# Experts' outputs as rows in memory, fetched per token by indirect DMA, in place of scatter products

### Which function is being tuned?

```python
def moe_swiglu(h, router_w, router_b, wg, wu, wd):
    logits = (h @ router_w).astype(jnp.float32) + router_b.astype(jnp.float32)
    top_val, top_idx = lax.top_k(logits, TOP_K)          # TOP_K = 2
    top_w = jax.nn.softmax(top_val, axis=-1)
    gates = jnp.sum(jax.nn.one_hot(top_idx, N_EXPERTS, dtype=jnp.float32) * top_w[..., None], axis=-2)
    out = jnp.zeros_like(h)
    for e in range(N_EXPERTS):
        out = out + gates[..., e:e + 1] * swiglu(h, wg[e], wu[e], wd[e])
    return out
...
    x = x + g2[:, None] * ffn
return rmsnorm(x, final_norm_w)
```

### Which lines change?

The output of round i, already multiplied by `gain`, is stored as rows i*128 to i*128+127 of a table in memory, `expert_rows`. For each token VectorE works out the row numbers of its two choices. After the last round GpSimd fetches them by four indirect DMAs (two per block of 128 tokens), and VectorE adds each to `x` with its gate. Scatter products, the gated selection, the accumulator and the last barrier are gone. The exponential of the gates runs off to one side, and the gates are divided out at the end. The row of the last norm is loaded before the rounds; the output is stored block by block. The 1024 rows that no round need write are filled by a copy of weights, issued in the weights' queue at stage `gate_b`. The diff, cut to its core:

```diff
# SyncE
+                if i == plan.stage["gate_b"][0]:
+                    sp.dma_start(expert_rows[(EXPERTS + 1) * P:, :], moe_down[0, 0:EXPERTS * P, :]
+                                 ).then_inc(sem("rows_moved"), 16)
...
-            sp.wait_ge(sem("x_final"), 2 + TT)
             for t in range(TT):
-                sp.dma_start(out[0, t * P:(t + 1) * P, :], A(0, TT, D)[:, t, :]).then_inc(out_written, 16)
+                sp.wait_ge(sem("x_final"), TT + t + 1)
+                sp.dma_start(out[0, t * P:(t + 1) * P, :], A(ECHOICE + 2 * t * D, D)).then_inc(out_written, 16)
# GpSimd
+            pool.wait_ge(sem("vector2"), 6)
+            pool.wait_ge(sem("scalar2"), 6)
+            for t in range(TT):
+                for j in range(2):
+                    row = rounds[:, 2 + TT * j + t:3 + TT * j + t].bitcast(mybir.dt.uint32)
+                    pool.indirect_dma_start(A(ECHOICE + (2 * t + j) * D, D), None, expert_rows,
+                                            bass.IndirectOffsetOnAxis(ap=row, axis=0)).then_inc(sem(f"chosen{t}"), 16)
# TensorE
-            def scatter(t):
-                for h in range(2):
-                    pe.matmul(ps[:, 6 + h, :], turned[:, t, :], A(EY, D)[:, h * 512:(h + 1) * 512],
-                              start=True, stop=True).then_inc(sem("scattered"), 1)
...
-                        if f == 0:
-                            if kind == 0:
-                                pe.wait_ge(sem("expert_out"), i * 2 + 3)
-                            else:
-                                pe.wait_ge(sem("moe_added"), i * 4 + 3)
-                            scatter(kind)
...
+                pe.wait_ge(sem("expert_out"), i * 2 + 2)
...
-                        for t in range(TT):
-                            pe.transpose(ps[:, 2, t * P:(t + 1) * P], gated[:, t, :], ident)
                         gather(sem("gathered"))
-            pe.wait_ge(sem("expert_out"), n_rounds * 2 + 3)
-            scatter(0)
-            pe.wait_ge(sem("moe_added"), n_rounds * 4 + 3)
-            scatter(1)
-            barrier()
# ScalarE
-                nc.scalar.copy(A(EY, D)[:, 0:512], ps[:, 4, :]).then_inc(sem("expert_out"), 1)
+            def store_output(block, copied):
+                act.wait_ge(sem("expert_out"), copied)
+                act.dma_start(expert_rows[bass.ds(block * P, P), :], A(EY, D)).then_inc(sem("rows_moved"), 16)
...
+            act.wait_ge(sem("rows_moved"), 16)
+            act.dma_start(A(FROW, D), w["final_norm_w_2"].rearrange("(a n) -> a n", a=1).broadcast_to([P, D])
+                          ).then_inc(sem("rows_moved"), 16)
...
-                    if m == 2:
-                        copy_output(i * E_STEPS + plan.steps)
+                    if m == 3:
+                        store_output(i, i * 2 + 2)
...
-                    if m == 36:
-                        act.wait_ge(sem("gathered"), i + 2)
-                        nc.scalar.copy(A(ETURN, TT * P), ps[:, 2, 0:TT * P])
...
+            store_output(n_rounds, n_rounds * 2 + 2)
+            act.wait_ge(sem("rows_moved"), n_rounds * 16 + 48)
+            f(small[:, 630:631], eps, ACT.Sqrt, sem("scalar2"))
# VectorE, ahead of the rounds (row numbers of the two choices)
+            over = A(MO + 64, TT, EXPERTS)
+            ts(over, lg, P + 0.5, ALU.is_gt, 1.0 * (EXPERTS - 1) * P, ALU.mult)
+            tt(over, over, lg, ALU.add)
+            stt(over, rank, -1.0 * P, over, ALU.mult, ALU.add)
+            for j in range(2):
+                tt(pick[j], pick[j], over, ALU.mult)
+                L(V.tensor_reduce(top[j], pick[j], AX.X, ALU.add))
+                ts(top[j], top[j], (EXPERTS + 1.0) * P - 1.0, ALU.add)
+                copy(rounds[:, 2 + TT * j:2 + TT * j + TT], top[j])
# VectorE, in a round
-                V.tensor_copy(A(EY, D)[:, 512:1024], ps[:, 5, :]).then_inc(sem("expert_out"), 1)
-            def add_output(i, t):
+                dve.wait_ge(sem("rows_moved"), moved)
                 for h in range(2):
-                    dve.wait_ge(sem("scattered"), i * 4 + (2 * t + h + 1))
                     sl = slice(h * 512, (h + 1) * 512)
-                    V.tensor_tensor(acc[:, t, sl], acc[:, t, sl], ps[:, 6 + h, :], ALU.add
-                                    ).then_inc(sem("moe_added"), 1)
+                    V.tensor_tensor(A(EY, D)[:, sl], ps[:, 4 + h, :], gain[:, sl], ALU.mult).then_inc(sem("expert_out"), 1)
# VectorE, the end
-            add_output(n_rounds, 0)
-            add_output(n_rounds, 1)
-            barrier()
-            tt(acc[:, 0, :], acc[:, 0, :], gain[:], ALU.mult)
-            tt(acc[:, 1, :], acc[:, 1, :], gain[:], ALU.mult)
-            tt(x[:], x[:], acc, ALU.add, sem("x_final"))
+            for t in range(TT):
+                dve.wait_ge(sem(f"chosen{t}"), 32)
+                for j, weight in enumerate((first, second)):
+                    stt(x[:, t, :], A(ECHOICE + (2 * t + j) * D, D), weight[:, t:t + 1], x[:, t, :], ALU.mult, ALU.add,
+                        sem("x_final") if j else None)
```

More of the change, by code:

```diff
@@ L281 @@
 FH, FT, FP = 2048, 13312, 15360
-XN, EG, EH, ES, ESEL, EGATED, ETURN, EY, MO = 10240, 12288, 13312, 14336, 15360, 15616, 15872, 16128, 17152
+XN, EG, EH, ES, ESEL, EY, MO, FROW, ECHOICE = 10240, 12288, 13312, 14336, 15360, 16128, 17152, 18176, 10240
 DOUT, DQKV, DKB, DGS, WRAW = 0, 2048, 5120, 6144, 7168
@@ L338, in build @@
         small = sb("small", 640)
-        rounds = ctx.enter_context(nc.sbuf_tensor("rounds", [P, 2], mybir.dt.int32))
-        routes = sb("routes", 2, TT, ROUNDS + 1)
+        rounds = ctx.enter_context(nc.sbuf_tensor("rounds", [P, 2 + 2 * TT], mybir.dt.int32))
+        slot_of = sb("slot_of", TT, ROUNDS + 1)
         h_low = ctx.enter_context(nc.sbuf_tensor("h_low", [P, KT, S], F32R))
@@ L472, in e_slot @@
             return (len(plan.chunks) + c) % RING
+        expert_rows = nc.dram_tensor("expert_rows", ((ROUNDS + 1) * P, D), F32, kind="Internal").ap()
         moe_gate, moe_up, moe_down = w["moe_w_gate_2"][0], w["moe_w_up_2"][0], w["moe_w_down_2"][0]
@@ L829, in _ @@
             token_chunk("v", 1, 2)
-            pe.wait_ge(sem("v_out"), 2)
+            pe.wait_ge(sem("vu_out"), 2)
             token_chunk("v", 2, 0)
@@ L889, in _ @@
             token_chunk("u", 1, 2)
-            pe.wait_ge(sem("u_out"), 2)
+            pe.wait_ge(sem("vu_out"), 8)
             token_chunk("gp_a", 0, 0)
-            pe.wait_ge(sem("u_out"), 4)
+            pe.wait_ge(sem("vu_out"), 10)
             pe.wait_ge(sem("branched"), 1)
@@ L1364, in _ @@
             mm.then_inc(sem("routed"), 1)
-            pe.wait_ge(sem("vector2"), 5)
+            pe.wait_ge(sem("vector2"), 4)
             mask = A(MO, TT, EXPERTS)
@@ L1374, in _ @@
             xn, hidden = A(XN, TT, D), A(EH, 2, 512)
-            select, gated, turned = A(ESEL, TT, P), A(EGATED, TT, P), A(ETURN, TT, P)
+            select = A(ESEL, TT, P)
             def gather(done):
@@ L1383, in gather @@
                 mm.then_inc(done, 1)
-            def scatter(t):
-                for h in range(2):
-                    pe.matmul(ps[:, 6 + h, :], turned[:, t, :], A(EY, D)[:, h * 512:(h + 1) * 512],
-                              start=True, stop=True).then_inc(sem("scattered"), 1)
             def turn_hidden(i, f):
                 pe.wait_ge(sem("moe_hidden"), i * GU + (f + 1))
-                if f < 2:
-                    pe.wait_ge(sem("moe_added"), i * 4 + (4 + f))
                 for j in range(4):
@@ L1399, in turn_hidden @@
                 mm.then_inc(sem("hidden_turned"), 1)
+            pe.wait_ge(sem("selected"), 1)
+            gather(sem("gathered"))
             pe.wait_ge(sem("vector2"), 6)
             n_rounds = pe.value_load(rounds[0:1, 0:1], min_val=EXPERTS, max_val=ROUNDS)
-            pe.wait_ge(sem("selected"), 1)
-            gather(sem("gathered"))
             with pe.Fori(0, n_rounds) as i:
@@ L1590, in _ @@
                     act.wait_ge(lin_done, lin0("v") + 2 * c + t + 1)
-                    copy(v[:, t, c * 512:(c + 1) * 512], ps[:, 2 * (c % 2) + t, :], sem("v_out"))
+                    copy(v[:, t, c * 512:(c + 1) * 512], ps[:, 2 * (c % 2) + t, :], sem("vu_out"))
                 feed(chunk_of("v", c + 1), 3)
@@ L1634, in _ @@
                     act.wait_ge(lin_done, lin0("u") + 2 * c + t + 1)
-                    copy(u[:, t, c * 512:(c + 1) * 512], ps[:, 2 * c + t, :], sem("u_out"))
+                    copy(u[:, t, c * 512:(c + 1) * 512], ps[:, 2 * c + t, :], sem("vu_out"))
                 feed((chunk_of("u", 1), chunk_of("gp_a"))[c], 3)
@@ L2037, in _ @@
             norm_stage(5)
-            act.wait_ge(sem("vector2"), 4)
+            act.wait_ge(sem("vector2"), 5)
             for t in range(TT):
@@ L2044, in gathered_high @@
                 nc.scalar.copy(tokens_hl[:, 0], A(EG, KT, P)).then_inc(sem("gathered_ready"), 1)
-            def copy_output(n_done):
-                act.wait_ge(lin_done, n_done)
```

(95 more changed lines are left out.)

### Where does the old version spend its time?

The page is one execution under the profiler, slowest core; times in us unless marked ns, Lnnn a source line. Parts: engine busy times, 40 slices in busy tenths (PEclk is TensorE's granted clock), DMA queues, the critical chain, the costliest instruction groups (busy, mean ns, idle before and its releaser), DMA issues.

```text
span 2444.9 us, 30446 instructions
## 1 busy us (share of the span) xinstructions
PE 2245.8 (92%) x12039; PEld 1887.2 (77%) x12039; DVE 1762.1 (72%) x1740; ACT 1332.5 (55%) x1402; POOL 75.2 (3%) x117
## 2 busy tenths in 40 slices
PE   4998989889999889999888799999999999999996
PEld 3976888779878585998786587777878787878784
DVE  5455677657764574676767698888888888888896
ACT  3663336545433412443563476767676667677674
POOL 0000000000010010001000000000000000000000
PEclk9999989989999989999898899999999999999998
DMA  8651763437874401667555399999999999989893
GB/s 298 213 209 72 253 231 131 145 123 252 292 247 154 147 27 63 223 241 288 194 181 189 109 357 335 343 333 345 333 350 334 345 339 336 362 316 366 307 369 145
DMA packets 242251, 604.98 MB, mean 247 GB/s; under 512 B 10489, under 2 KB 19060, under 8 KB 241140
## 3 DMA queue, kind: packets, MB, share of 16 engines
q1 hardware_dynamic: 226676, 526.07, 59.6%
q0 software_dynamic: 14016, 75.58, 8.6%
q10 hardware_dynamic: 1472, 2.10, 0.2%
HBM read 601.11 MB, written 2.62 MB: 247 GB/s over the span
## 4 chain that ended last, share of the span: by engine, by line
PE 66%; DVE 13%; DMA 9%; ACT 7%; issue 4%; DVEq 0%; ACTq 0%; SPq 0%; POOL 0%; POOLq 0%
PE ps L1413 15%; PE ps L679 15%; PE ps L720 8%; PE ps L1418 7%; PE ps L701 5%; ACT w_high L2062 4%; DMA ring<-in_moe_w_down 3%; DMA ring<-in_moe_w_up 3%; DVE ada L2111 2%; PE ps L764 2%; DVE w_low L3021 2%; DVE arena L2102 1%; PE ps L1388 1%; DVE ring_low L2102 1%; PE ps L1381 1%
## 5 line engine op out<-in xcount | busy, mean ns | idle before, releaser
L3021 DVE TENSOR_TENSOR w_low<-ring,w_high 128x2048 fp32r<-128x2048 f32 x336 | 762.2, 2287 | 152.9 <-PE ps L1418 116.5
L2062 ACT CAST w_high<-ring 128x2048 fp32r<-128x2048 f32 x336 | 640.1, 1913 | 270.2 <-PE ps L1418 150.8
L1471 ACT CAST part_high<-ring 128x1024 fp32r<-128x1024 f32 x287 | 297.4, 1049 | 367.4 <-PE ps L720 148.7
L2102 DVE TENSOR_TENSOR ring_low<-ring,part_high 128x1024 fp32r<-128x1024 f32 x287 | 340.6, 1218 | 194.5 <-ACT part_high L1471 193.0
L1413 PE MATMUL ps<-w_high,tokens_hl 128*128 128x512 f32 x1792 | 456.1, 397 | 7.0 <-ACT w_high L2062 7.0
L1413 PEld LDWEIGHTS ps<-w_high,tokens_hl 128*128 128x128 f32 x1792 | 334.5, 189 | 82.2 <-issue 7.7
L720 PE MATMUL ps<-part_high,arena_split 128*128 128x512 f32 x752 | 242.5, 404 | 13.4 <-DVE arena_split L2102 6.1
L1418 PE MATMUL ps<-w_low,tokens_hl 128*128 128x512 f32 x896 | 240.5, 390 | 0.0
L1413 PE MATMUL ps<-w_high,hidden_hl 128*128 128x512 f32 x896 | 224.4, 392 | 0.0
L1418 PEld LDWEIGHTS ps<-w_low,tokens_hl 128*128 128x128 f32 x896 | 168.8, 188 | 35.8
L1413 PEld LDWEIGHTS ps<-w_high,hidden_hl 128*128 128x128 f32 x896 | 166.4, 188 | 34.4
(11 more groups left out here) (280 smaller groups left out, 2360.1 us busy)
## 6 DMA issues: line engine op xcount, KB each, us to landing
ring<-in_moe_w_gate SPq DMA_DIRECT2D x56, 2048.0 KB, 8.0
ring<-in_moe_w_up SPq DMA_DIRECT2D x56, 2048.0 KB, 9.0
ring<-in_moe_w_down SPq DMA_DIRECT2D x56, 2048.0 KB, 9.6
slab<-in_ada_w POOLq DMA_DIRECT2D x64, 768.0 KB, 5.3
ring<-in_w_in SPq DMA_DIRECT2D x22, 2048.0 KB, 9.3
ring<-in_w_ff SPq DMA_DIRECT2D x16, 2048.0 KB, 8.8
ring<-in_cd_w_in SPq DMA_DIRECT2D x7, 2048.0 KB, 9.1
slab<-in_w_ada POOLq DMA_DIRECT2D x16, 768.0 KB, 6.9
```

What stands on the lines that cost most here:

```text
L1471: L(nc.scalar.copy(o, i), s)
L2062: nc.scalar.copy(high, whole).then_inc(sem("high_ready"), 1)
L2102: L(V.tensor_tensor(o, a, b, op), s)
L3021: V.tensor_tensor(low, whole, high.bitcast(F32), ALU.subtract).then_inc(sem("low_ready"), 1)
```

### How fast was the old version?

| what | value |
|---|---|
| median of 3 runs | 2448.63 us (2447.28 to 2453.13) |
| the profiled execution's own time | 2446.74 us |
| its span | 2444.9 us |
| mean granted clock of TensorE | 0.964 |
| busy share of PE / VectorE / ScalarE / GpSimd | 92% / 72% / 55% / 3% |
| read from memory, written | 601.11 MB, 2.62 MB |
| from 1652 to 1783 us (inside the expert rounds): PE busy, VectorE, ScalarE | 128.41 us, 112.22 us, 91.86 us of 131 |
| same stretch: DMA share, rate | 0.94, 342 GB/s |

### What happened to the run time?

New time over old: 0.9871, so faster.

The changed kernel takes 2419.82 us (median of 4 runs, 2409.11 to 2424.68) where the kernel before takes 2449.78 us in the same comparison (4 runs, 2447.28 to 2453.13). The ratio is 0.9871 with a 95% interval of 0.9831 to 0.9911: 30 us less. The profiled execution of the changed kernel took 2424.68 us, its span is 2422.9 us, 22.0 us under the span before.

A forecast was written before the change was run, and what follows sets the result against it. It took the rounds as bound by PE's order, with the three-slot weight ring close behind. 2448.6 - 32 (rounds) - 2 (ahead) + 5 (end), rounded up a little for store contention, gave 2421 us, range 2406 to 2438.

The forecast's parts named there:

- The scatters stand in TensorE's order, so their 4 us a round and the 1.5 us of waits before them lie on the path: Eight expert rounds: 3.97 us of scatter matmuls and 1.5 us of PE waits per 130.1 us round lie on the path.
- About 6 us a round at the most, 2 of them go to the ring of weight slots and the stores, 4 stay, 32 us in all: Expert rounds: scatters, selection turning and VectorE additions vanish, about 6 us; three-slot ring and stores take 2; 8 x 4 = 32.
- 83 us: Expert rounds before the change: time that casts of weight chunks waited for weights from memory, over the rounds.
- Ahead of the rounds 2 us less: Before the expert rounds: selection built some 2 us earlier, without the exponential; new row arithmetic lies under the first gather.
- The end becomes 5 us longer: After the last round: a store, four indirect fetches and four fused additions take about 30 us where 25 stood.
- the sum of the new end, 30 us: After the last round: store landing a few us, fetches some 10 us, plus four fused additions, about 30 us together.
- The copy of 4 MB costs nothing: Copy filling spare rows goes where weight loads wait for slots; taken as zero.

### Why the time fell by 30 us and the forecast held, with two of its terms off

**The cause.** The change took out of each expert round an exchange between TensorE and VectorE: two groups of scatter products in TensorE's order, each of which had to wait for VectorE (for the copy of the output, then for the additions that free the PSUM banks), and the turning of a selection. With this exchange put back into the changed kernel, rows in memory and fetches kept, the time from the first to the last expert product went from 1009.7 back to 1035.3 us, against 1034.9 in the kernel before, and the whole kernel to 2447.3 us against 2449.5 for the kernel before in that comparison. So the rounds hold 25 us of the gain. With VectorE's part of the work put back alone, and nobody waiting for it, the rounds took no longer (1005.1 us).

**"The scatters stand in TensorE's order, so their 4 us a round and the 1.5 us of waits before them lie on the path": right, but only down to the pace of memory.** With only half of each weight chunk loaded, so that memory holds nothing up, the kernels before and after differ by 42.6 us, and the parts of the exchange account for it: 31.7 us of scatter products, 8.9 us of waits before them, 1.8 us for turning the selection. Three quarters are TensorE's own work. With full loads the changed kernel stands 23.8 us above what TensorE's order needs (1009.7 against 985.9 us), since there memory sets the pace, at about 126 us a round against 123. By this sum the first 24 us of whatever is put back into TensorE's order are covered. That is what happened to the scatter products put back without their waits: 30.1 us of matmuls lengthened the stretch by 3.7 us, to 1013.4, near the 985.9 + 30.1 = 1016.0 that TensorE's order needs. With the waits put back as well nothing was left to cover them, and they came out in full: 15.2 us of waits and 1.8 us of turning made up most of the 21.9 us more. This does not say that waits cost more than products, only that they were put back second; no run has the waits without the products.

**"About 6 us a round at the most, 2 of them go to the ring of weight slots and the stores, 4 stay, 32 us in all": the mechanism held, the first size was too large.** With half loads it is 42.6 us, 5.3 a round, not 6. With full loads it is 25.2 us, 3.15 a round. Memory thus takes back 2.2 us a round, near the 2 of the forecast. It shows in the casts that turn ring slots into operands: of their idle time loads of the three kinds of weights ended 117.9 us before and 181.1 us after, TensorE 150.8 us before and 61.6 us after. (The forecast read 83 us for the first of these: that is two kinds of weights; the third, with 34.9 us, is not in the row it read.) The DMA engines moved 341 GB/s in the rounds before and 354 GB/s after, the stored rows included. Part of what memory takes back may be the change's own doing: without the row stores in the rounds the stretch was 9.3 us shorter in one pair of traces and 4.7 in another, where 8 x 0.52 MB at the 349 GB/s of the weights (352 MB in 1009.7 us) would take 12 us; and single traces differ by about 5.

The Trainium skill says in "Perfetto Trace Analysis", section "Roofline", that one core alone can draw more than its share of 358 GB/s and is bounded by its 16 DMA engines at about 435. The trace agrees as far as it goes: between 1650 and 1920 us slices of 6.75 us reach 404 to 409 GB/s, while the mean of the rounds stays at 354. The Trainium skill says in "DMA: Bandwidth & Descriptors", section "Issuing engines are not separate DMA queues", that transfers started by different engines run on the same 16 DMA engines and interleave. The trace is in line with it: a row store of 0.5 MB, issued by ScalarE beside the weights issued by SyncE, took 6.9 us (median of eight) to land in the rounds, and 2.6 us at the end, when no weights were on their way.

**"Ahead of the rounds 2 us less": right.** From the router's first product to the first expert product it was 26.9 us and is 24.2: 2.7 us less.

**"The end becomes 5 us longer": wrong, it became 1.3 us shorter.** The new parts were sized well: the store landed in 2.6 us and the fetches took 9.7 us, where 10 were forecast. The step that failed is the sum of the new end, 30 us, which has no overlap in it; it measured 24.2. The changed kernel works by halves. VectorE adds the first block while the second is being fetched, so 2.6 of the 5.2 us of additions come after the last landing. ScalarE squares the first block while VectorE adds the second, and one scaling of 1.3 us is last where two took 2.5. The table load of 1.3 us, which stood in the chain before, runs beside the store. Together that is 2.6 + 1.1 + 1.2 + 1.3, about 6 us (an estimate from the durations in the two traces), the size of the miss; what the 30 us held one by one the forecast does not say. This miss of 6 us and the miss of 7 us in the rounds went in opposite directions, and that the forecast of 2421 us met 2420 so closely is luck for that part.

**"The copy of 4 MB costs nothing": right, though the profiled pair seems to say otherwise.** In the profiled execution the changed kernel reached the router 7.2 us later. But it was 7.7 us late at 753.9 us already, 25 us before the copy was issued at 778.5. These are the same products in the kernel before and in the changed one (by tile, 700 to 800 us):

```profile
L1054 PE MATMUL ps<-ring,hT x32: 272/275/275, 746.2 to 749.7; 128*128 128x128 f32 x32
```

```profile
L1066 PE MATMUL ps<-ring,hT x32: 272/275/275, 753.9 to 757.3; 128*128 128x128 f32 x32
```

From that earlier point to the router's product it took 610.9 us with the copy and 611.4 without; over all eight kernels traced, six of them with the copy, 609.1 to 611.4. The chunk of weights issued right behind the copy landed after 21.7 us in place of 7.7, at about 801 us, and was wanted at 837.7.

Up to 753.9 us the two kernels run the same program. Half of the 7.7 us arises at a single wait of TensorE for VectorE, some 340 us after the start, and VectorE had waited there for a load of the slab `in_w_ada` (from the timelines of PE and DVE, first the kernel before, then the changed one):

```profile
341.73 3.58 PE L701 MATMUL ps<-ring_low,h_high 128*128 128x16 f32 x16 [3.83 <-DVE ring_low L2102]
...
339.53 1.82 DVE L2111 SCALAR_TENSOR_TENSOR ada<-slab,small,ada 128x1536 f32<-128x1536 f32 x1 [2.63 <-DMA slab<-in_w_ada]
```

```profile
347.01 3.58 PE L713 MATMUL ps<-ring_low,h_high 128*128 128x16 f32 x16 [7.75 <-DVE ring_low L2088]
...
344.81 1.82 DVE L2097 SCALAR_TENSOR_TENSOR ada<-slab,small,ada 128x1536 f32<-128x1536 f32 x1 [5.32 <-DMA slab<-in_w_ada]
```

Just before this wait the changed kernel was 1.2 us late (335.4 against 334.3 us), behind it 5.3 us. TensorE's granted clock is lower as well in the stretch as a whole:

```profile
0.00:745.00 745.00, 662.86 (x3740) 575.04 (x3741) 466.85 (x573) 345.76 (x503) 40.11 (x67) 0.96 0.58 204
```

```profile
0.00:745.00 745.00, 656.76 (x3704) 569.54 (x3705) 467.15 (x573) 345.01 (x502) 40.28 (x67) 0.95 0.57 204
```

The first line is the kernel before, the second the changed one. A lower clock can be a result of such waits as well as a cause: from 350 to 375 us, behind the longer one, it was 0.89 in the changed kernel and 1.00 in the kernel before. Over the eight kernels the point at 753.9 us was reached between 740.4 us (granted clock 0.96) and 755.1 us (0.93). This spread of 14.7 us is half the effect measured here. The late start of 7.2 us is most of what parts the 22.0 us of the profiled pair from the 30 us of the medians; what makes loads early in the kernel land sooner or later from run to run stays open.

### What carries over to other kernels?

When two limits of a loop lie close together, taking work away yields only the distance to the second one. Halving the loads before and after a change shows what the second limit takes back: here 42.6 us against 25.2. For the same reason work put back piece by piece has no price of its own: the first piece falls into the gap between the limits and seems free (30.1 us of products for 3.7 us), and the next is paid in full. The price of a piece is read where the other limit is out of the way: there the products were 31.7 us of the 42.6 and their waits 8.9. Before a difference between two traces is explained, cut both at common events and see in which stretch it arises: 7 us of these two arose ahead of anything that was changed.

### What did the runs show of the hardware?

- A store of 0.5 MB from SBUF landed 2.63 us after its issue with no weights on their way, and in the rounds, beside weight loads at some 350 GB/s, after 6.9 us (median of eight). An indirect fetch of 128 rows of 4 KB took 0.94 to 1.01 us of GpSimd's issue, and the next began 1.24 to 1.31 us after it began. The landing took 5.5 us (median) with four under way: 2.1 MB in 9.7 us, 216 GB/s.
- A copy of 4 MB from memory to memory took 14.8 us from issue to landing, and a load of 2 MB issued behind it in the same queue 21.7 us where 7.7 was seen without it.
- 30.1 us of float32 matmuls added to TensorE's program in the rounds lengthened it by 3.7 us, while TensorE's busy share had read 98% (961 of 980 us). The busy time in the same 980 us rose by 13.8 us only, to 975.0. The busy share does not show how much an engine can still take.
